# Four of eleven column blocks of an input projection, multiplied with tokens on the partitions and transposed back

### What does this kernel compute?

```python
h = x + 0.5 * swiglu(rms_norm(x, ffn1_norm), w_gate, w_up, w_down)
u = rms_norm(h, mix_norm) @ w_in            # [256, 2048] @ [2048, 5384]
q, k, v, qi, ki, wi, rr, rk, rv, wd, ad, gd = split_columns(u)
a = dsa_attention(rope(q), rope(k), v, rope(qi), rope(ki), wi)
# rr, rk, rv: 1024 columns each, shifted by one token and mixed, then the recurrence
r = rwkv7_time_mix(rr, rk, rv, wd, ad, gd, ...)
h = h + concat([a, r]) @ w_out
h = h + 0.5 * swiglu(rms_norm(h, ffn2_norm), ...)
out = rms_norm(h, final_norm)
```

### What does the change do?

Blocks 1, 3, 4 and 5 are multiplied by `project_tokens`: 128 tokens by 128 rows are stationary and the 512 weight columns move, 12 matmuls to a group, with tokens on the partitions. `tokens_out` on ScalarE then scales each token's row out of PSUM into a new buffer, `turn_in` on TensorE transposes it by 8 transposes of 128x128 into a round of psT or psM, and `in_out` on VectorE copies that round to where k, v or r are kept. The four new rounds ("in", c) take psT, psT, psM and psT, and some steps around them are put at other groups.

```diff
         qi = at("qi", [P, 5, S], stage, plus=2 * KB)
+        tokens = at("tokens", [P, TB, COLS], arena, 8, 4 * KB)
         center = at("center", [P, P], stage, plus=7 * KB)
...
         KV_COL = 8
+        BY_TOKENS = (1, 3, 4, 5)
 
...
                     mm = project_channels(pA, (0, 1), base, 0, 0, j, j * KT, j == 0, j == GD - 1)
+                elif c in BY_TOKENS:
+                    project_tokens((psA, psB)[c % 2], xh, xl, base, 0, 0, j, j * KT, j == 0, j == GD - 1)
+                    continue
                 else:
...
 
+        def tokens_out(c):
+
+            A.wait_ge(group_used, m0 + (c + 1) * GD)
+            A.wait_ge(in_read, c)
+            if c != BY_TOKENS[0]:
+                full(A, "in", BY_TOKENS[BY_TOKENS.index(c) - 1])
+            for tb in range(TB):
+                last = A.activation(tokens[:, tb, :], (psA, psB)[c % 2][:, tb, :], ACT.Copy, scale=rstd[:, 1, tb:tb + 1])
+            last.then_inc(in_read, 1)
+
+        def turn_in(c):
+
+            T.wait_ge(in_read, c + 1)
+            ps = fill("in", c)
+            for i in range(4):
+                for tb in range(TB):
+                    mm = T.transpose(ps[:, i * S + tb * P:i * S + tb * P + P], tokens[:, tb, i * P:(i + 1) * P], ident)
+            filled(mm)
+
         def in_out(c):
 
+            half = 4 * ((c - 1) % 2)
+            into = (k, v, r)[(c - 1) // 2][:, half:half + 4, :]
+            if c in BY_TOKENS:
+                vread(V.tensor_copy(into, tiles(full(V, "in", c))), "in", c)
+                return
             ps = (pA, pB)[c % 2]
             nc.vector.wait_ge(group_used, m0 + (c + 1) * GD)
-            if c == 1:
-                stored(nc.vector, "scale", 0)
-            half = 4 * ((c - 1) % 2)
-            scaled((k, v, r)[(c - 1) // 2][:, half:half + 4, :], tiles(ps)).then_inc(in_read, 1)
+            stored(nc.vector, "scale", 0)
+            scaled(into, tiles(ps)).then_inc(in_read, 1)
 
...
         T_, M_ = 2, 3
-        rounds = [("scale", 0, T_), ("small", 0, M_), ("z", 0, T_), ("za", 0, M_), ("z", 1, T_), ("za", 1, M_),
-                  ("kn", 0, T_), ("kb", 0, M_), ("kb", 1, T_), ("b0", 0, M_), ("b0", 1, T_), ("k0", 0, T_),
-                  ("k0", 1, M_), ("at", 0, T_), ("at", 1, M_), ("vt", 0, T_), ("vt", 1, M_), ("akv", 0, T_), ("akv", 1, M_),
-                  ("bt", 0, T_), ("bt", 1, M_), ("m1", 0, T_), ("kt", 0, M_), ("m2", 0, T_),
+        rounds = [("scale", 0, T_), ("small", 0, M_), ("z", 0, T_), ("za", 0, M_), ("z", 1, T_), ("za", 1, M_), ("in", 1, T_),
+                  ("kn", 0, T_), ("kb", 0, M_), ("kb", 1, T_), ("in", 3, T_), ("b0", 0, M_), ("b0", 1, T_), ("k0", 0, T_),
+                  ("k0", 1, M_), ("in", 4, M_), ("at", 0, T_), ("at", 1, M_), ("vt", 0, T_), ("vt", 1, M_), ("akv", 0, T_), ("akv", 1, M_),
+                  ("in", 5, T_), ("bt", 0, T_), ("bt", 1, M_), ("m1", 0, T_), ("kt", 0, M_), ("m2", 0, T_),
                   ("kt", 1, M_), ("sa0", 0, T_), ("sa0", 1, M_), ("gt", 0, T_), ("gt", 1, M_), ("st", 0, T_),
...
             need(A, ("temp_zero", "k0", "k1", "v0", "v1", "r0")[c - 1])
-            A.wait_ge(in_read, c + 1)
+            if c in BY_TOKENS:
+                stored(A, "in", c)
+            else:
+                A.wait_ge(in_read, c + 1)
             for t in range(4):
...
             V.wait_ge(tables_landed, 16)
+            splits(19, 21)
             in_out(1)
-            splits(19, 21)
-            lerp_dve(1)
 
...
                 splits(21 + i, 22 + i)
+            lerp_dve(1)
             splits(23, 24)
...
             splits(43, 44)
-            in_out(4)
             substitute(0, 1)
             splits(44, 45)
+            in_out(4)
             substitute(1, 3)
...
             splits(51, 52)
-            in_out(5)
             substitute(13, 14)
...
             splits(54, 55)
+            in_out(5)
             substitute(18, 20)
...
             sigmoids("za", iclr, "a0", 0)
-            splits(18, 20)
+            splits(18, 19)
+            tokens_out(1)
+            splits(19, 20)
             sigmoids("z", sw, "w0", 1)
             sigmoids("za", iclr, "a0", 1)
-            splits(20, 21)
+            splits(20, 22)
             shift_act(1)
-            splits(21, 24)
+            splits(22, 24)
             need(A, "lsum")
...
             adone(A.activation(hstat[:, 1, :], hstat[:, 0, :], ACT.Sqrt), "kk_root")
-            splits(33, 39)
+            splits(33, 35)
+            tokens_out(3)
+            splits(35, 39)
             shift_act(3)
...
                 aread(A.copy(bx0[:, RH * i:RH * i + RH, :], ps[:, :].rearrange("p (j a) -> p j a", a=C)), "b0", i)
-            splits(40, 45)
+            splits(40, 43)
+            tokens_out(4)
+            splits(43, 45)
             shift_act(4)
...
                 copy_tokens("vt", v_tok, i)
-            splits(51, 53)
+            tokens_out(5)
+            splits(51, 54)
+            turned_in_place("akv", akv)
+            splits(54, 57)
+            for i in range(2):
+                copy_tokens("bt", b_tok, i)
+            splits(57, 58)
             need(A, "v1")
             shift_act(5)
-            splits(53, 54)
-            turned_in_place("akv", akv)
-            splits(54, 56)
-            for i in range(2):
-                copy_tokens("bt", b_tok, i)
-            splits(56, 60)
+            splits(58, 60)
             need(A, "tt_diag")
...
             decay_and_rate(1)
-            win_groups(17, 28)
+            win_groups(17, 18)
+            turn_in(1)
+            win_groups(18, 28)
             T.wait_ge(tables_landed, 16)
...
             spread("kb", hstat)
-            win_groups(32, 36)
+            win_groups(32, 34)
+            turn_in(3)
+            win_groups(34, 36)
             need(T, "b_dec")
...
             systems("k0", k, kk)
-            win_groups(39, 42)
+            win_groups(39, 41)
+            turn_in(4)
+            win_groups(41, 43)
             turn_tokens("at", lambda t, i: kk[:, t, i * P:(i + 1) * P])
-            win_groups(42, 47)
+            win_groups(43, 47)
             need(T, "v1")
...
             win_groups(50, 52)
+            turn_in(5)
+            win_groups(52, 54)
             turn_tokens("bt", lambda t, i: iclr[:, t, i * P:(i + 1) * P])
-            win_groups(52, 57)
+            win_groups(54, 57)
             combine_first()
```

### What did one profiled run look like?

One profiled execution on the slowest core, in us unless ns is written; L12 is line 12 of the kernel. 1 busy time (PEld: TensorE's weight loads), 2 busy tenths in 40 slices (PEclk: granted clock), 3 DMA queues, 4 the chain that ended last, 5 costly groups with the idle time before them and its releaser, 6 DMA issues.

```text
span 1883.7 us, 28821 instructions
## 1 busy us (share of the span) xinstructions
PE 1863.6 (99%) x10881; PEld 1583.2 (84%) x10881; DVE 1075.5 (57%) x1158; ACT 880.2 (47%) x1071; POOL 11.0 (1%) x23
## 2 busy tenths in 40 slices
PE   8999999999999999999999999999999999999997
PEld 7888888888888889999998788888888888888886
DVE  5555555555554545688867856555555555554443
ACT  6444444444444444755535656444444444444443
POOL 1000000000000000000000000000000000000000
PEclk9999999999999999999999999999999999999999
DMA  7776667777667667565433557776777667666663
GB/s 243 218 214 218 214 206 218 232 225 217 214 183 228 217 214 236 179 187 146 136 106 110 188 184 243 236 219 215 213 217 215 212 209 221 215 220 195 191 194 129
DMA packets 207848, 380.34 MB, mean 202 GB/s; under 512 B 16016, under 2 KB 35728, under 8 KB 207504
## 3 DMA queue, kind: packets, MB, share of 16 engines
q1 hardware_dynamic: 206912, 378.46, 65.2%
q10 hardware_dynamic: 336, 0.60, 0.1%
q0 software_dynamic: 512, 0.06, 0.0%
HBM read 360.19 MB, written 18.87 MB: 201 GB/s over the span
## 4 chain that ended last, share of the span: by engine, by line
PE 96%; DVE 2%; ACT 1%; issue 0%; DMA 0%; SPq 0%; ACTq 0%; DVEq 0%
PE psB L342 40%; PE psA L342 40%; PE psB L842 6%; PE psA L842 4%; PE psM L342 1%; PE psA L853 1%; DVE wlo L325 1%; DVE y L1066 0%; DMA x<-in_x 0%; PE psM L1910 0%; DVE score L1158 0%; DVE top L1157 0%; PE psT L1243 0%; PE psM L1897 0%; DVE lsum L1396 0%
## 5 line engine op out<-in xcount | busy, mean ns | idle before, releaser
L325 DVE TENSOR_TENSOR wlo<-raw,whi 128x1024 fp32r<-128x1024 f32 (+1 forms) x648 | 787.6, 1217 | 750.0 <-ACT whi L316 734.6
L316 ACT CAST whi<-raw 128x1024 fp32r<-128x1024 f32 (+1 forms) x648 | 676.7, 1046 | 918.2 <-PE psB L342 383.0
L342 PE MATMUL psA<-whi,xh 128*128 128x512 f32 (+1 forms) x736 | 283.9, 386 | 0.0
L342 PE MATMUL psA<-whi,xl 128*128 128x512 f32 (+1 forms) x736 | 283.4, 385 | 0.0
L342 PE MATMUL psA<-wlo,xh 128*128 128x512 f32 (+1 forms) x736 | 283.4, 385 | 0.0
L342 PE MATMUL psB<-whi,xh 128*128 128x512 f32 x704 | 274.0, 389 | 0.0
L342 PE MATMUL psB<-wlo,xh 128*128 128x512 f32 x704 | 273.9, 389 | 0.0
L342 PE MATMUL psB<-whi,xl 128*128 128x512 f32 x704 | 273.9, 389 | 0.0
L342 PEld LDWEIGHTS psA<-whi,xl 128*128 128x128 f32 x736 | 138.4, 188 | 27.6
L342 PEld LDWEIGHTS psA<-whi,xh 128*128 128x128 f32 x736 | 138.4, 188 | 27.6
L342 PEld LDWEIGHTS psA<-wlo,xh 128*128 128x128 f32 x736 | 138.5, 188 | 27.3
(11 more groups left out here) (375 smaller groups left out, 2101.9 us busy)
## 6 DMA issues: line engine op xcount, KB each, us to landing
raw<-in_ffn_w_gate SPq DMA_DIRECT2D x176, 512.0 KB, 4.3
raw<-in_ffn_w_up SPq DMA_DIRECT2D x176, 512.0 KB, 4.5
raw<-in_ffn_w_down SPq DMA_DIRECT2D x176, 512.0 KB, 4.2
raw<-in_w_in SPq DMA_DIRECT2D x80, 512.0 KB, 3.6
raw<-in_w_out SPq DMA_DIRECT2D x32, 512.0 KB, 4.1
quads_dram<-stage SPq DMA_DIRECT2D x88, 128.0 KB, 2.3
stage<-quads_dram SPq DMA_DIRECT2D x22, 512.0 KB, 6.4
x<-in_x SPq DMA_DIRECT2D x4, 512.0 KB, 7.5
```

Of the source, the lines that this page charges most:

```text
L316: nc.scalar.copy(whi[:, slot, :, 0:ncol], raw[:, slot, :, 0:ncol]).then_inc(hi_ready, 1)
L325: nc.vector.tensor_tensor(wlo[:, slot, :, 0:ncol], raw[:, slot, :, 0:ncol], whi[:, slot, :, 0:ncol].bitcast(F32), ALU.subtract).then_inc(l ...
L342: mm = nc.tensor.matmul(ps[:, tb, 0:ncol], lhs[:, k0 + t, tok], rhs[:, slot, t, 0:ncol], start=(first and t == 0 and p == 0), stop=(last a ...
```

### How fast was the old version?

| | |
|---|---|
| median of 3 runs | 1884.55 us (1884.39 to 1885.58) |
| the profiled execution | 1885.51 us, span 1883.7 us |
| TensorE matmuls (PE) | 1863.6 us busy (99%) |
| VectorE (DVE) | 1075.5 us busy (57%) |
| ScalarE (ACT) | 880.2 us busy (47%) |
| mean granted clock | 0.998 |
| between 740 and 935 us | PE 194.74 of 195.00 us, DVE 158.28, ACT 117.75 |
| between 800 and 830 us | DVE 28.25 of 30.00 us |
| ScalarE activation of 128x512 floats (L364) | 0.603 us |

### What was expected?

The prediction took TensorE to bound the kernel, waiting for nobody between 740 and 935 us. Its terms: 1884.55 - 5.1 (groups) + 3.8 (turns) + 3.9 (new wait) + 0.4 ("kb") = 1887.6 us, range 1883.9 to 1890.4.

### Did it help?

About level: a run takes 0.26% more time than it did.

The changed kernel takes 1890.16 us (median of 9 runs, 1888.25 to 1891.19) against 1884.55 us (9 runs, 1884.13 to 1885.93). The ratio is 1.0026 with a 95% interval of 1.0018 to 1.0034: 5.6 us more, where 3.05 us more were forecast. The profiled execution took 1888.54 us and is one of the quick ones.

The account below looks back on a forecast made before the run.

Parts of the forecast that it names:

- What bounds the kernel: TensorE between 740 and 935 us: busy 194.74 of 195.00 us, so any new wait goes straight to the end.
- The gain: TensorE's 32 changed groups: 12 x 0.227 = 2.72 us as tokens against 2.88 us as channels, 5.1 us less.
- The turns: TensorE's four sets of 8 transposes with their switches: about 0.95 us each, 3.8 us more in all.
- The new wait: Round ("in", 4) on TensorE waits until VectorE has masked k0 out of psM: 3.4 + 0.5 = 3.9 us.
- The wait for the reciprocal in front of "kb": Round "kb", whose reciprocal VectorE delivers just in time: 0.4 us added.
- The other way that the forecast named: VectorE, 94% busy between 800 and 830 us, falls behind; TensorE waits about 1 us at two places: 1889.5 us.
- within 0.2%: Whole kernel: no change by the bound of 0.2%, though a little slower, chance 0.62; slower had 0.34, faster 0.04.

### Why was the prediction right about the wait and 2.6 us short?

The main cause of the 5.6 us lost is one wait. `turn_in(4)` stands behind group 40 and goes to a PSUM pair that VectorE reads only behind 8 us of stream transposes, so TensorE, which bounds the kernel, stands still for 3.97 us, and then its clock falls to 1.2 GHz for 3.4 to 6.8 us, which costs another 1.6 to 2.7 us. With that turn two groups later and one set of other transposes one group later, all else as changed, the kernel took 1883.83 us; with a wait for the same read put into the kernel before, without any turn, 1890.35 us.

- **What bounds the kernel.** The forecast said that TensorE waits for nobody here, so that any new wait goes to the end. That held, and nothing behind the stage took any of it back: from the start of the input projection's last column block to the end of the span it is 832.0 us in the kernel before (from 1051.73 us) and in the changed one (from 1054.74 us). The wait alone, put into the kernel before, moved the end by 5.6 us, by 5.0 us if what lies before block 1 is left out, of which the hole is 3.5 us.
- **The gain.** Forecast: 32 groups at 2.72 in place of 2.88 us, 5.1 us. The changed kernel's matmuls of 512 columns do start 0.227 us apart (849.05 back to 846.33 us is 12 of them), and the 24 groups of blocks 1, 3 and 4 with two turns brought TensorE 2.0 us forward between the start of block 1 and the end of block 4, where 24 x 0.16 - 2 x 0.87 = 2.1 us were due. The Trainium skill's page "TensorE: Matmul & The Clock Gate", section "Back-to-back issue gap", has columns / 2.4 GHz + 2.5 ns as the gap of an isolated matmul at the full clock, that is 109.2 and 215.8 ns. As an estimate by that figure of the page, 24 x 109.2 - 12 x 215.8 ns leaves 0.03 us for a group; the trace of the full queue differs, with 120 and 227 ns, and the measurement decides: each matmul pays about 13 ns beside its columns (120 - 256 / 2.4 and 227 - 512 / 2.4), and half as many matmuls pay it half as often.
- **The turns.** Forecast 0.95 us each, 3.8 in sum; measured 0.87 and 3.5. It had been taken from two sets in a row in the kernel before, and 1.67 / 2 + 0.08 = 0.92 us had been rounded up.
- **The new wait.** Forecast 3.9 us, from three rows: where VectorE's last mask ends, when TensorE gets through group 41, and how long the stream transposes are. Measured 3.97 us, and TensorE's waits name the pair and the instruction that was named in advance.
- **The wait for the reciprocal in front of "kb", 0.4 us.** It did not come; TensorE has no wait there. The other way that the forecast named, VectorE falling behind so that TensorE waits about 1 us at each of two further places (b0 and the later substitution), had 1889.5 us, which is nearer to the measured time than 1887.6 us. Neither of its waits is in the trace, so its figure came near for another reason.
- **The step that failed.** The sum took a wait of 3.9 us for a cost of 3.9 us: a term for the clock was missing. With the hole filled by 16 matmuls that nobody needs, the turn started at the same moment, the granted clock stayed at 1.00 and the kernel took 1887.82 us, 3.05 us above the kernel before; with the hole left empty it is 5.6 us. So the missing term is about 2.5 us. That the forecast, which had no clock term, also says 3.05 us is luck in part: without the 0.4 us for "kb" and with the turns at 3.5 us its terms give 2.3 us, and from the start of block 1 on the filled kernel's trace has 2.5 us. The time still lies in the forecast range of 1883.9 to 1890.4 us, but near its upper end, and the side held likelier, "within 0.2%" with a chance of 0.62, was missed: the change is slower by 0.26 to 0.3%, though the interval of the ratio starts at 0.18%. The Trainium skill's page "TensorE: Matmul & The Clock Gate", section "What's actually happening", says that the throttled state is the default and that activity releases it, with 1.2 and 2.4 GHz as the two levels. By that rule the traces agree: the clock fell behind waits of 3.3 and 3.8 us, came back while TensorE worked, and stayed up behind a wait of 1.09 us.
- **The rest of the 5.6 us, and what is left open.** The terms sum to 4.0 to 5.1 us, and 5.6 us are measured. The difference lies for the most part ahead of block 1, the first changed column block, where the kernels do not differ. From the start of block 1 to the end of the span the changed kernel takes 4.2, 5.2 and 5.3 us more than the kernel before in its three profiled executions, and the form with the turn later takes 1.5 us less, where -5.1 + 3.5 = -1.6 us were due. Block 1 itself begins anywhere between 743.54 and 744.94 us in the eight profiled executions, without regard to the kernel, and that scatter is in every median. What is open is a few tenths of a us within the stage. A part may be that the first 512-column matmul behind other work keeps the next one 0.31 us away (755.70 to 756.01 us), the 256-column one 0.22 us (757.41 to 757.63 us in the kernel before); no run took this apart.

### What carries over to other kernels?

Where one engine's queue is full, price a new step in it by the moment at which its PSUM buffer comes free, and not by its own length: the four turns cost 3.5 us, the place of one of them 6.3 us (1890.16 - 1883.83). If TensorE has to wait for some microseconds, add what the clock takes afterwards; here that was 1.6 to 2.7 us for a hole of 3.97 us and nothing for one of 1.09 us. Look for a later place first, which gave all of it back here, and only then for filler work, which gave back the clock's part alone.

### What did the runs show of the hardware that was not expected?

- A hole of 3.97 us in TensorE's work took 1.6 us more in one execution and 2.7 us in two others of the same kernel, with 3.4 us and 6.8 us at the lower clock. The time of a kernel with such a hole scatters for that reason too: 1888.25 to 1891.19 us, against 1884.13 to 1885.93 us for the kernel before. Its nine runs form two groups, 1888.25 to 1888.72 us at a mean granted clock of 0.997 and 1889.93 to 1891.19 us at 0.996.
- The clock need not fall inside the wait. In the kernel before with only a wait added, TensorE stood still for 3.30 us, took up work at 856.22 us with 256-column matmuls 0.12 us apart, and was slowed to 0.21 us apart only from 857.39 us on.
- At the lower level 8 transposes of 128x128 took 1.94 us where they take 1.04 us at the full clock, and 512-column matmuls started 0.43 us apart instead of 0.227 us.
